# The recurrence's operations spread between the heads of the attention, and two modulation units beside the gates

### Which function is being tuned?

```python
# recurrence branch of layer 0 (da = 512 channels; 256 prompt rows and 32 sample rows)
r = sigmoid(gate_r); i = sigmoid(gate_i)
log_a = -8 * r * softplus(-lam)
a = exp(log_a)
u = sqrt(-expm1(2 * log_a)) * (i * xc)
h = linear_scan(a, u, h0)                 # h[t] = a[t] * h[t-1] + u[t]
ya = h * gelu(ga)
# attention branch, each of 8 heads, for three tiles of query rows (128, 128, 32)
s = q @ k.T * 64 ** -0.5 + bias
yb = softmax(s) @ v
y = concatenate([ya, yb]) @ w_out0
mod[1] = silu(c) @ w_mod[1] + b_mod[1]    # of layer 1, needed only there
```

### What does the change do?

The recurrence's operations are taken out of the stretch before the first softmax. ScalarE and VectorE each get a function `lru(n)`, called at the end of attention unit n: exponentials and tanh of the decay in units 0 to 7 (ScalarE), products in 8 and 9 (VectorE), the root in 12 and the gelu's tanh in 13 (ScalarE), a product in 14, the scans in 15 to 18 and the last products in 19 to 21 (VectorE). TensorE does the two modulation units before it issues the first scores, as soon as the sigmoids of the recurrence gate have been read out of PSUM (`gate_r`), and in bank 3 instead of 6.

```diff
@@ -149,7 +149,7 @@
 SLOT, NTH, BEFORE = slots_of(UNITS)
 
 SEMS = """ld_small ld_rest ld_att ld_state st_mix st_small st_out w_used mod_row mod_t cond lamn lame lam sq ss rms h
- proj_ps proj_ev v_ps v_ev pad conv hst gate_ps gate_i lru_a lru_w ya
+ proj_ps proj_ev v_ps v_ev pad conv hst gate_ps gate_r gate_i lru_a lru_w ya
  s_ps s_sm p_exp p_nrm pt_ps pt_sb pv_ps pv_sb out_ps out_x
  tm_ps tm_sb h2_st lg_ps zeroed score sct_ps mask picked cnt_ps pick_ps pick_sb perm perm_ps order mask_s
  rank_ps flag gate_parts sel tab_ps ig tab_e onehot
@@ -518,20 +518,20 @@
                 mm(ps[n % 2][0:P, 0:nk], qT[b:b + DHB, c, t0:t0 + P], keys[b:b + DHB, c, 0:nk],
                    start=True, stop=True).then_inc(sem["s_ps"], 1)
 
+            def mod1(u):
+
+                if u >= 2 and u % 2 == 0:
+                    pe.wait_ge(sem["mod_row"], MOD_B + u // 2)
+                mod_unit(1, u, 3 if u < MOD_AHEAD else 6)
+                if u >= 2 and u % 2 == 0:
+                    mod_turn(1, u // 2 - 1, 7)
+
+            pe.wait_ge(sem["gate_r"], 1)
+            for u in range(MOD_AHEAD):
+                mod1(u)
             pe.wait_ge(sem["gate_i"], 1)
             scores(0)
             scores(1)
-
-            def mod1(u):
-
-                if u >= 2 and u % 2 == 0:
-                    pe.wait_ge(sem["mod_row"], MOD_B + u // 2)
-                mod_unit(1, u, 6)
-                if u >= 2 and u % 2 == 0:
-                    mod_turn(1, u // 2 - 1, 7)
-
-            for u in range(MOD_AHEAD):
-                mod1(u)
             for n, (j, hd) in enumerate(units):
                 t0, P = TILES[j]
                 if n + 2 < len(units):
@@ -1031,22 +1031,31 @@
 
             act.wait_ge(sem["gate_ps"], 1)
             for c in range(4):
-                (A(rg[:, c, :], ps[c][:, 0:XW], ACT.Sigmoid, bias=M("abr")[:, c:c + 1]))
+                ins = A(rg[:, c, :], ps[c][:, 0:XW], ACT.Sigmoid, bias=M("abr")[:, c:c + 1])
+            ins.then_inc(sem["gate_r"], 1)
             act.wait_ge(sem["gate_ps"], 2)
             for c in range(3):
                 (A(ig_[:, c, :], ps[4 + c][:, 0:XW], ACT.Sigmoid, bias=M("abi")[:, c:c + 1]))
             L(A(ig_[:, 3, :], ps[7][:, 0:XW], ACT.Sigmoid, bias=M("abi")[:, 3:4]), "gate_i")
-            act.wait_ge(sem["lam"], 1)
-            for c in range(4):
-                (A(aa[:, c, :], rg[:, c, :], ACT.Exp, scale=lamw[:, 6, c:c + 1]))
-            for c in range(4):
-                ins = A(tt_[:, c, :], rg[:, c, :], ACT.Tanh, scale=lamw[:, 7, c:c + 1])
-            L(ins, "lru_a")
-            act.wait_ge(sem["lru_w"], 1)
-            L(A(tt_[:, :, :], tt_[:, :, :], ACT.Sqrt), "lru_a")
-            L(A(rg[:, :, 0:T], rg[:, :, 0:T], ACT.Tanh, scale=0.7978845608028654), "lru_a")
             for b in range(MOD_AHEAD // 2):
-                mod_rows(1, b, 6)
+                mod_rows(1, b, 3)
+
+
+            def lru(n):
+
+                if n < 4:
+                    if n == 0:
+                        act.wait_ge(sem["lam"], 1)
+                    A(aa[:, n, :], rg[:, n, :], ACT.Exp, scale=lamw[:, 6, n:n + 1])
+                elif n < 8:
+                    ins = A(tt_[:, n - 4, :], rg[:, n - 4, :], ACT.Tanh, scale=lamw[:, 7, n - 4:n - 3])
+                    if n == 7:
+                        ins.then_inc(sem["lru_a"], 1)
+                elif n == 12:
+                    act.wait_ge(sem["lru_w"], 1)
+                    A(tt_[:, :, :], tt_[:, :, :], ACT.Sqrt).then_inc(sem["lru_a"], 1)
+                elif n == 13:
+                    A(rg[:, :, 0:T], rg[:, :, 0:T], ACT.Tanh, scale=0.7978845608028654).then_inc(sem["lru_a"], 1)
 
             def softmax_exp(n):
                 P, nk = TILES[n // 8][1], (128, 256, T)[n // 8]
@@ -1075,6 +1084,7 @@
                 b = DHB * (hd % 2)
                 A(ycat[b:b + DHB, 4 + hd // 2, t0:t0 + P], ps[4 + n % 2][b:b + DHB, 0:P], ACT.Copy)\
                     .then_inc(sem["pv_sb"], 1)
+                lru(n)
 
             def moe(l):
                 B = NR * l
@@ -1318,23 +1328,32 @@
             L(V.memset(biasP0[0:64, :, 64:128], -1e30))
             L(V.memset(biasP1[0:64, :, 192:256], -1e30))
 
-            dve.wait_ge(sem["lru_a"], 1)
-            L(tt(rg[:, :, 0:T], hh[:, :, 0:T], gaT, ALU.mult))
-            L(tt(ig_, ig_, xc, ALU.mult))
-            L(tt(xc, aa, aa, ALU.mult))
-            L(stt(tt_, xc, 1.0, tt_, ALU.add, ALU.mult), "lru_w")
-            dve.wait_ge(sem["lru_a"], 2)
-            L(tt(tt_, tt_, ig_, ALU.mult))
-            for c in range(4):
-                L.go(V.tensor_tensor_scan(hh[:, c, 0:NP_], aa[:, c, 0:NP_], tt_[:, c, 0:NP_], 0.0, ALU.mult, ALU.add))
-                L(V.tensor_tensor_scan(hh[:, c, SEG:SEG + NS], aa[:, c, SEG:SEG + NS], tt_[:, c, SEG:SEG + NS],
-                                       M("ah0")[:, c:c + 1], ALU.mult, ALU.add))
-            L(V.tensor_copy(hst[:, :, 0:1], hh[:, :, NP_ - 1:NP_]))
-            L(V.tensor_copy(hst[:, :, 1:2], hh[:, :, SEG + NS - 1:SEG + NS]), "hst")
-            dve.wait_ge(sem["lru_a"], 3)
-            L(stt(gaT, rg[:, :, 0:T], 1.0, gaT, ALU.add, ALU.mult))
-            L(stt(ycat[:, 0:4, 0:NP_], hh[:, :, 0:NP_], 0.5, gaT[:, :, 0:NP_], ALU.mult, ALU.mult))
-            L(stt(ycat[:, 0:4, NP_:T], hh[:, :, SEG:SEG + NS], 0.5, gaT[:, :, NP_:T], ALU.mult, ALU.mult), "ya")
+            def lru(n):
+
+                if n == 8:
+                    dve.wait_ge(sem["lru_a"], 1)
+                    L.go(tt(rg[:, :, 0:T], hh[:, :, 0:T], gaT, ALU.mult))
+                    L(tt(ig_, ig_, xc, ALU.mult))
+                elif n == 9:
+                    L(tt(xc, aa, aa, ALU.mult))
+                    L(stt(tt_, xc, 1.0, tt_, ALU.add, ALU.mult), "lru_w")
+                elif n == 14:
+                    dve.wait_ge(sem["lru_a"], 2)
+                    L(tt(tt_, tt_, ig_, ALU.mult))
+                elif 15 <= n < 19:
+                    c = n - 15
+                    L.go(V.tensor_tensor_scan(hh[:, c, 0:NP_], aa[:, c, 0:NP_], tt_[:, c, 0:NP_], 0.0, ALU.mult, ALU.add))
+                    L(V.tensor_tensor_scan(hh[:, c, SEG:SEG + NS], aa[:, c, SEG:SEG + NS], tt_[:, c, SEG:SEG + NS],
+                                           M("ah0")[:, c:c + 1], ALU.mult, ALU.add))
+                elif n == 19:
+                    L(V.tensor_copy(hst[:, :, 0:1], hh[:, :, NP_ - 1:NP_]))
+                    L(V.tensor_copy(hst[:, :, 1:2], hh[:, :, SEG + NS - 1:SEG + NS]), "hst")
+                elif n == 20:
+                    dve.wait_ge(sem["lru_a"], 3)
+                    L(stt(gaT, rg[:, :, 0:T], 1.0, gaT, ALU.add, ALU.mult))
+                elif n == 21:
+                    L(stt(ycat[:, 0:4, 0:NP_], hh[:, :, 0:NP_], 0.5, gaT[:, :, 0:NP_], ALU.mult, ALU.mult))
+                    L(stt(ycat[:, 0:4, NP_:T], hh[:, :, SEG:SEG + NS], 0.5, gaT[:, :, NP_:T], ALU.mult, ALU.mult), "ya")
 
             def softmax_max(n):
 
```

### Where does the old version spend its time?

The page is one execution under the profiler, slowest core; times in us unless marked ns, Lnnn a source line. Parts: engine busy times, 40 slices in busy tenths (PEclk is TensorE's granted clock), DMA queues, the critical chain, the costliest instruction groups (busy, mean ns, idle before and its releaser), DMA issues.

```text
span 1920.1 us, 24864 instructions
## 1 busy us (share of the span) xinstructions
PE 1782.2 (93%) x8824; PEld 1036.8 (54%) x8824; DVE 905.6 (47%) x2596; ACT 264.5 (14%) x591; POOL 117.5 (6%) x119
## 2 busy tenths in 40 slices
PE   5995998999999999998999788878999999999996
PEld 2652456645444444444777688756645454444443
DVE  3204233545555555545563545335445555555545
ACT  1113330110000000001121121101100000000001
POOL 0000000100000000000000123100100000000000
PEclk9997568999999999999899799679999999999999
DMA  9873644579999999995232000014679999999990
GB/s 380 317 283 114 228 189 197 219 283 420 419 415 411 419 376 408 419 420 217 89 142 88 1 1 1 3 42 202 250 315 419 419 396 415 420 366 417 419 419 40
DMA packets 81809, 528.03 MB, mean 275 GB/s; under 512 B 13681, under 2 KB 14209, under 8 KB 20977
## 3 DMA queue, kind: packets, MB, share of 16 engines
q1 hardware_dynamic: 68256, 496.14, 63.9%
q0 software_dynamic: 9600, 20.03, 2.9%
q10 hardware_dynamic: 3824, 10.20, 1.5%
HBM read 535.14 MB, written 5.86 MB: 282 GB/s over the span
## 4 chain that ended last, share of the span: by engine, by line
PE 87%; DVE 6%; DMA 3%; issue 2%; ACT 1%; POOL 0%; SPq 0%; ACTq 0%; DVEq 0%; POOLq 0%
PE ps L649 23%; PE ps L457 14%; PE ps L692 13%; PE ps L675 12%; PE ps L632 3%; PE ps L420 3%; DVE arena L1220 2%; PE ps L429 2%; PE ps L595 1%; DMA ring<-in_wexp 1%; PE ps L895 1%; PE ps L898 1%; PE ps L555 1%; PE ps L437 1%; PE ps L659 1%
## 5 line engine op out<-in xcount | busy, mean ns | idle before, releaser
L1226 DVE SCALAR_TENSOR_TENSOR x<-ps,mod,x 128x256 f32<-128x256 f32 x1088 | 349.7, 363 | 193.1 <-PE ps L692 122.1
L649 PE MATMUL ps<-arena 128*64 128x512 f32 (+2 forms) x1184 | 326.4, 597 | 0.0
L692 PE MATMUL ps<-arena 128*128 128x288 f32 x1024 | 280.0, 416 | 6.4 <-DVE x L1226 4.3
L692 PEld LDWEIGHTS ps<-arena 128*128 128x128 f32 x1024 | 186.3, 190 | 138.7 <-issue 91.6
L649 PE MATMUL ps<-ring,arena 128*32 128x512 f32 (+2 forms) x864 | 225.3, 596 | 0.0
L457 PE MATMUL ps<-h,ring 128*128 128x288 f32 x768 | 193.5, 415 | 2.9 <-DVE h L1223 2.9
L649 PEld LDWEIGHTS ps<-arena 128*64 128x64 f32 (+2 forms) x1184 | 101.8, 138 | 142.0 <-issue 140.9
L457 PEld LDWEIGHTS ps<-h,ring 128*128 128x128 f32 x768 | 148.3, 194 | 45.1 <-issue 3.8
L1220 DVE TENSOR_TENSOR arena<-ps,arena 128x256 f32<-128x256 f32 (+7 forms) x149 | 56.5, 386 | 210.7 <-issue 168.1
L675 PE MATMUL ps<-ring,arena 128*32 128x512 f32 (+2 forms) x576 | 132.7, 608 | 3.4 <-DMA ring<-in_wexp 3.4
L675 PE MATMUL ps<-arena 128*64 128x512 f32 (+2 forms) x448 | 131.2, 597 | 0.0
(11 more groups left out here) (267 smaller groups left out, 1697.1 us busy)
## 6 DMA issues: line engine op xcount, KB each, us to landing
arena<-in_wexp SPq DMA_DIRECT2D x210, 1024.0 KB, 16.6
ring<-in_wexp SPq DMA_DIRECT2D x180, 1024.0 KB, 16.3
ring<-in_wmod SPq DMA_DIRECT2D x48, 1024.0 KB, 7.2
ring<-in_win SPq DMA_DIRECT2D x26, 1024.0 KB, 4.9
ring<-in_wout SPq DMA_DIRECT2D x8, 1024.0 KB, 4.8
h_rows<-arena ACTq DMA_DIRECT2D x4, 512.0 KB, 2.6
x<-in_x ACTq DMA_DIRECT2D x1, 1152.0 KB, 16.2
out_y<-h SPq DMA_DIRECT2D x2, 576.0 KB, 2.8
```

Source lines behind the costliest of these rows:

```text
L649: last = mm(ps[2][w, :], xgT[:, r % 2, 4 * q + k, w], unit(("gu", l, s0 + i, q))[:, k * 512:(k + 1) * 512], start=(q == 0 and k == 0), sto ...
L692: mm(ps[ADD_BANKS[c]][:, 0:T], yb[:, r % 2, c * 128:(c + 1) * 128], onehot[:, r % 2, :], start=True, stop=True).then_inc(sem["add_ps"], 1)
L1226: return V.scalar_tensor_tensor(out=o, in0=a, scalar=s, in1=b, op0=op0, op1=op1)
```

### How fast was the old version?

| what | value |
|---|---|
| median of 3 runs | 1918.64 us (1918.17 to 1921.17) |
| the profiled execution's own time | 1921.94 us |
| its span in the trace | 1920.1 us |
| PE busy | 1782.2 us (93%) |
| DVE busy | 905.6 us (47%) |
| ACT busy | 264.5 us (14%) |
| POOL busy | 117.5 us (6%) |
| PE's share of the chain that ended last | 87% |
| mean granted TensorE clock | 0.934 of full speed |

### What happened to the run time?

Change in run time: -0.55%.

The changed kernel took 1908.82 us (median of 4 runs, 1908.18 to 1912.28) against 1919.91 us for the kernel before (median of 4 runs, 1918.17 to 1922.64): ratio 0.9945, 95% interval 0.9927 to 0.9963. That is 11.1 us less. The profiled execution of the changed kernel took 1912.28 us with a span of 1910.5 us, so the two spans are 9.6 us apart.

The account below looks back on a forecast made before the run. The prediction took a three-engine chain to hold back the first softmax, then the matrix engine's pace to set the end. About 18 us saved less 4 us charged gave net 14 us: 1904.5 us, range 1892 to 1914.

Parts of the forecast that it names:

- a chain over three engines: Before the first softmax: TensorE idles 18.39 us for VectorE, which must finish the whole recurrence, including ScalarE's table load and root.
- TensorE's own pace: From the start of the attention's softmax on: TensorE is busy 10.00 us of 10.00, so its pace sets the end.
- The gain: Between the first two score pairs: of 22.37 us some 4 remain, as the softmax begins at once; about 18 us saved.
- booked as a small cost: At the first scores: they come about 1 us later, because the two modulation units now stand ahead of them.
- The return: Between attention heads: recurrence work comes back in slices, most fitting beside TensorE; three do not quite, charged 4 us.
- I charge 4 us for all: Total for VectorE products in heads 8 and 9 (2.8 us each) and head 12's root, blocking ScalarE 3.7 us.
- the way to a slower kernel: Middle heads: new stalls keep the clock at 0.50 through the 24 us fast stretch, some 20 us more; slower given 0.06.
- the forecast of 14 us: Whole kernel: net saving of 14 us, from about 18 us saved before the softmax less 4 us charged for slices.
- The other doubt: From the start: with the idle gap gone the clock stays high, giving up to 10 us more; no separate chance given.

### Why was the prediction right, and which term was off?

The forecast was 1904.5 us, range 1892 to 1914, as 18 us saved ahead of the first softmax less 4 us returned behind it. Measured were 1908.82 us, which is 11 us less than before.

The main cause of the 11 us: the softmax of the first head no longer waits for the whole recurrence. Before the change TensorE stood 18.39 us for VectorE ahead of its second pair of score products; after it, the first transpose of the attention comes 20.2 us earlier (counted from the same gate product in both traces). About half is given back in the middle of the attention, and the trace shows where: 3.1 us of stall behind the square root, and 7.2 us because the granted TensorE clock falls behind that stall (20.2 less 3.1 less the 9.9 us that are left at the output projection). Those 9.9 us go to the end nearly unchanged.

- **What bounds the kernel there.** The prediction said a chain over three engines holds the softmax back until the recurrence is done, and afterwards TensorE's own pace sets the end. The first is right; the second is right but for the 3.10 us in which TensorE waits for ScalarE behind the root.
- **The gain, forecast at 18 us, was 20.2.** The score products were forecast about 1 us later, because the two modulation units now stand ahead of them; they are 0.7 us later (160.98 us against 160.27). Of the 22.37 us from the first pair of score products to the next, 4 us were to remain, for a softmax and a table load; 1.45 us remained, as the second pair waits only for VectorE's first operations on the scores and not for the exponential. What was missed besides is that the units' row must be copied by ScalarE ahead of the first exponential: with the units put back behind the scores, that copy waited 4.17 us and the first transpose came 3.6 us later. So the move of the two units, booked as a small cost, is worth 3.6 us, though only together with the spread: moved alone, with the recurrence still in one piece, it left the first transpose where it was and the time the same (ratio 1.0017, interval 0.9986 to 1.0048).
- **The return, forecast at 4 us, was 10.3: this term was mis-sized.** The step that failed is "I charge 4 us for all". The two units with 2.8 us of long VectorE products (8 and 9) were charged and cost nothing; they ran beside TensorE at the low clock, with no idle row between 164.22 us and the root. The root behind unit 12 cost 3.10 us of stall, as ScalarE was blocked for 3.78 us by two table loads of 1.28 and its own 1.17. That is near the whole charge. The 7.2 us of slower products behind it were only named, as the way to a slower kernel, priced at 20 us for a fast stretch lost as a whole (by its own terms that way ends at 1924.5 us and not at the 1923 it gave); 10 us of its 24 were lost. The two misses are of opposite sign (2.2 more gained, 6.3 more returned), and leave 4 us; in the medians the forecast of 14 us was 3 us too high. That it came so near is partly luck.
- **That the stall makes the clock fall, and not the place or the slices of work,** is shown three ways, each by one trace. With the root replaced by a function that needs no load, the stall was 0.24 us, the clock stayed at 1.00, and the projection came 9.8 us earlier. With the root moved from unit 12 to unit 19, loads and all, TensorE never stood, the clock kept its 24 us, and the projection came 20.1 us before that of the kernel before (median 1901.52 us). With one more root at unit 12 of the old kernel, a stall of 3.08 us made the projection 10.9 us later. In all these traces the clock had risen at the same place, 47.6 to 48.0 us behind the first transpose, so the differences lie behind it.
- **The other doubt,** that the clock might stay high from the start once the idle gap is gone, did not come true. The gap was not wholly gone: TensorE still waited 2.18, 0.96 and 1.30 us between 157 and 164 us, and the clock fell to 0.50 near 164 us. It then stayed at 0.50 until 212 us, though TensorE was busy all the time from 164.7 us on (47.30 us of 47.30).

A windows row of the changed kernel for the start of that stretch, which a busy share alone would call healthy:

```profile
164.00:174.00 10.00, 9.78 (x39) 4.86 (x43) 2.55 (x12) 3.43 (x12) 0.00 (x0) 0.51 0.63 242
```

What stays open: why the clock rose 30 us earlier in one execution, that of the old kernel with the two units alone moved. Its instructions are those of the kernel before from the first softmax on, but not ahead of it, so chance is likely and not shown. Among 50 executions of the kernel before 14 took less than 1909 us; their mean granted clock was 0.940 to 0.942, like the 0.941 of that execution, and that of the other 36 was 0.931 to 0.936. This fits such early rises, but only that one was seen in a profile. These executions also blur the medians, so effects of 3 to 4 us here are read from traces alone. Open too is how much of the stall belongs to the kind of unit behind the root: the one at unit 12 lacks the 2-column products, which take 1.05 us at the high clock, so a neighbour that has them would by estimate have left a stall of some 2 us.

### What carries over to other kernels?

Work that is spread into the slack of a pipeline is priced by what the busiest engine has left to do there, at its clock there, and not by its own length. At the low clock a unit took TensorE 3.7 to 6.7 us, and one with 3.8 us of modulation work hid a ScalarE block of 3.8 us in full; at the high clock a unit took 2.6 to 3.5 us, the same block met 1.07 us of modulation work and left a stall of 3.1 us, and the clock that fell behind it cost twice that again. So, as far as these two places show, put operations that come with table loads where the busiest engine has most left to do. And when a long wait is taken away, look again at what stands in each engine's program ahead of the first dependent operation: the copy of a row that nobody waited for before was worth 3.6 us.

### What did the runs show of the hardware?

- A TensorE stall of about 3 us was enough to halve the granted clock: 1.00 before it, 0.50 within 2 us of its begin, in the changed kernel (twice), in the one with the recurrence alone spread and in the old kernel with an added root. In the changed kernel it did not come back at once when TensorE was busy again; the next rise was near 239 us, 12 us after the stall's end. The Trainium skill ("TensorE: Matmul & The Clock Gate", What's actually happening) says that the gate sets the clock by how busy the array has been recently and that "activity releases the throttle". The fall behind the stall agrees with it; the low clock under an unbroken stream of products, in the next point, does not follow from it, and there the measurement decides.
- TensorE busy for 10.00 us of 10.00 in the profile is no sign of a high clock. The kernel before ran without an idle row at 0.50 for 48 us (from 184 to 232), and its clock fell near 256 us with no idle row before it. So the level has to be read from the granted clock, never from the busy share.
- The same attention instructions, in the same order, had their clock rise at 202 us in one execution and at 232 in another, worth 15.8 us at the projection. Ahead of the attention the two kernels differ by the place of the two modulation units.
- A switch of ScalarE's table cost 1.3 us from the end of one operation to the start of the next: in the changed kernel the root ended at 224.68 us, the load began at 224.70 and the exponential at 226.00; with the root moved to unit 19 these are 251.96, 251.98 and 253.28. The Trainium skill ("ScalarE: Activation LUTs", What ACT_TABLE_LOAD costs) gives about 1283 ns for the load, which agrees, and a drain of some 1380 ns besides, which does not show here; the measurement decides. The Trainium skill ("ScalarE: Activation LUTs", Table sets: the hidden batching unit) has tanh and the exponential in one set. The trace agrees: no load stands between the tanh at 228.54 us and the exponential at 229.61 in the changed kernel.
